# Row tiles of x no longer loaded, and the first query chunks rounded and split

**Profiler page.** One profiled execution on the slowest core, in us unless ns is written; L12 is line 12 of the kernel. 1 busy time (PEld: TensorE's weight loads), 2 busy tenths in 40 slices (PEclk: granted clock), 3 DMA queues, 4 the chain that ended last, 5 costly groups with the idle time before them and its releaser, 6 DMA issues.

```text
span 328.1 us, 5002 instructions; the slowest of 8 cores (324.6 to 328.1 us)
## 1 busy us (share of the span) xinstructions
PE 314.3 (96%) x1775; PEld 240.1 (73%) x1775; DVE 239.6 (73%) x452; ACT 207.9 (63%) x369; POOL 32.4 (10%) x69
## 2 busy tenths in 40 slices
PE   8699899999999999999999999999999999999990
PEld 6377288998887789999995776995456556765840
DVE  2535779764687747476769978866498899989884
ACT  3666456747563545355459583675799999986742
POOL 3004940010010203203000000000000000000000
PEclk9799999999999999999999999999999999999996
DMA  6999890512553563059396999986999999999911
GB/s 138 274 318 328 279 315 12 191 67 64 193 146 110 158 229 113 18 169 322 125 317 234 288 341 317 307 298 213 332 319 318 348 352 337 321 309 329 355 69 32
DMA packets 21653, 76.31 MB, mean 233 GB/s; under 512 B 2427, under 2 KB 2555, under 8 KB 21629
## 3 DMA queue, kind: packets, MB, share of 16 engines
q1 hardware_dynamic: 21549, 75.73, 70.9%
q0 software_dynamic: 80, 0.26, 0.2%
HBM read 75.72 MB, written 0.26 MB: 232 GB/s over the span
## 4 chain that ended last, share of the span: by engine, by line
PE 85%; DMA 9%; DVE 3%; ACT 1%; SPq 1%; issue 0%; ACTq 0%
PE bank L1503 18%; PE bank L1504 18%; PE bank L1505 18%; PE bank L1536 9%; DMA raw<-stream 9%; PE bank L1802 6%; PE bank L1803 5%; PE bank L1547 3%; PE bank L1871 2%; PE bank L1843 1%; PE bank L1610 1%; PE bank L1611 1%; DVE w_l L535 1%; ACT w_h L529 1%; PE bank L1578 1%; PE bank L1577 1%
## 5 line engine op out<-in xcount | busy, mean ns | idle before, releaser
L535 DVE TENSOR_TENSOR w_l<-raw,w_h 128x1024 fp32r<-128x1024 f32 x55 | 66.6, 1228 | 14.2 <-ACT w_h L529 13.9
L529 ACT ACTIVATE w_h<-raw 128x1024 fp32r<-128x1024 f32 x55 | 56.2, 1050 | 4.6 <-DMA raw<-stream 2.8
L535 DVE TENSOR_TENSOR w_l<-more,w_h 128x1024 fp32r<-128x1024 f32 x40 | 47.8, 1220 | 8.3 <-ACT w_h L529 8.0
L529 ACT ACTIVATE w_h<-more 128x1024 fp32r<-128x1024 f32 x40 | 41.1, 1053 | 1.8 <-DMA more<-stream 1.0
L1503 PE MATMUL bank<-w_h,x_l 128*128 128x256 f32 x128 | 37.0, 289 | 0.0
L1505 PE MATMUL bank<-w_h,x_h 128*128 128x256 f32 x128 | 36.2, 283 | 0.0
L1504 PE MATMUL bank<-w_l,x_h 128*128 128x256 f32 x128 | 36.2, 283 | 0.0
L1503 PE MATMUL bank<-w_h,a_l 128*66 128x512 f32 x72 | 33.4, 463 | 0.2 <-DVE a_l L1315 0.2
L1504 PE MATMUL bank<-w_l,a_h 128*66 128x512 f32 x72 | 28.4, 394 | 0.0
L1505 PE MATMUL bank<-w_h,a_h 128*66 128x512 f32 x72 | 28.3, 393 | 0.0
L1503 PE MATMUL bank<-x_h,w_l 128*128 128x512 f32 x64 | 25.8, 404 | 0.0
(11 more groups left out here) (233 smaller groups left out, 714.6 us busy)
## 6 DMA issues: line engine op xcount, KB each, us to landing
raw<-stream SPq DMA_DIRECT2D x77, 512.0 KB, 7.6
more<-stream SPq DMA_DIRECT2D x50, 512.0 KB, 9.4
more_m<-stream SPq DMA_DIRECT2D x12, 512.0 KB, 11.8
raw<-stream SPq DMA_DIRECT2D x6, 256.0 KB, 7.5
cst<-consts SPq DMA_DIRECT2D x1, 364.5 KB, 10.5
h<-own SPq DMA_DIRECT2D x1, 264.0 KB
xot<-own_t SPq DMA_DIRECT2D x1, 264.0 KB, 9.5
k_s<-g_final POOLq DMA_DIRECT2D x1, 256.0 KB, 5.5
```

The costliest lines, as they stand in the source:

```text
L529: nc.scalar.activation(cut_slot(c)[0], entry(r), ACT.Copy).then_inc(rounded, 1)
L535: nc.vector.tensor_tensor(o_l, entry(r), o_h.bitcast(F32), ALU.subtract).then_inc(split, 1)
```

**Timings so far.**

| | before |
|---|---|
| time, median of 2 runs | 330.51 us (329.87 to 331.15) |
| time of the profiled execution | 329.87 us |
| its span, slowest core | 328.1 us (cores 324.6 to 328.1) |
| TensorE matmul busy | 314.3 us (96%) |
| VectorE busy | 239.6 us (73%) |
| ScalarE busy | 207.9 us (63%) |
| GpSimd busy | 32.4 us (10%) |
| DMA | 76.31 MB, mean 233 GB/s |
| chain that ended last | TensorE 85%, DMA 9%, VectorE 3%, ScalarE 1% |

**Computes.**

```python
def rmsnorm(x, g):
    y = xf * lax.rsqrt(jnp.mean(xf * xf, axis=-1, keepdims=True) + EPS)
    return (y * g)

# per layer, x is (1, 512, 1024) float32
h = x
h = h + hybrid_mixer(rmsnorm(h, g_mix), w_in, b_forget, g_fox, g_moba, w_out)
...
# in hybrid_mixer: a is the normalised input
proj = a @ w_in          # q_f, k_f, v_f, f_logit, q_m, k_m, v_m
```

**Change tried.**

- The row tiles `xs` are gone from the stream. ScalarE squares the transposed tiles (`square_x`), GpSimd adds up the eight squares with seven additions, and TensorE sums over partitions with four matmuls against ones (step `XR`), into columns of a PSUM bank. VectorE copies these and works out 1/rms from them, after the third query chunk's split rather than ahead of all steps.
- The first group's four query chunks are not in `DIRECT` any more, so they are rounded and split. The own columns (`xot`) are split ahead of them (step `XO`).
- The fourth key chunk comes behind the query chunks in the stream. Its unit has a bank of its own. `RX` stands behind the query chunks on TensorE. On VectorE and ScalarE, the scaling and splitting of the first three key units stand behind the splits of chunks 3 to 9.
- The own rows and constants are loaded earlier. The matmuls on zeros at the start are 12 of 512 columns and 15 small ones instead of 16 of 512.

```diff
-DIRECT = {kq_chunk("Q", 0, j) for j in range(KT // 2)} | {kq_chunk("Q", 1, j) for j in (2, 3)} | \
+DIRECT = {kq_chunk("Q", 1, j) for j in (2, 3)} | \
          {WO0, WO0 + 2, WQ0 + 5} | {UP0 + 8 * b + kk for b in range(NBLK) for kk in DIRECT_GATES[b]} | \
...
 def ring_order():
-    k3 = kq_chunk("K", 0, 3)
     order = [("xT", 0), ("w", 0)] + [("xT", i) for i in range(1, 4)] + \
-            [("w", 1), ("xs", 0), ("xs", 1), ("w", 2), ("xs", 2), ("xs", 3), ("w", 3), ("w", 4), ("w", k3)]
-    for c in [c for c in range(5, NW) if c != k3]:
+            [("w", 1), ("w", 2), ("w", 3), ("w", 4)]
+    for c in range(5, NW):
         order += {W_IN + 2: [("ms", 0)], W_IN + 3: [("ms", 1)], W_IN + 4: [("mT", 0)], W_IN + 5: [("mT", 1)]}.get(c, [])
...
 W0_PIECE = [2, 6]
-SQUARED = [sum(e[0] in ("xs", "ms") for e in RING[:r + 1]) for r in range(NRING)]
+SQUARED = [sum(e[0] == "ms" for e in RING[:r + 1]) for r in range(NRING)]
 RAW = 6
...
         if g == 0:
-            pe.extend([("K", 0, 1), ("K", 0, 2), ("RX",)] + [("Q", 0, j) for j in range(KT // 2)])
-            ew.extend([("RX",), ("K", 0, 0), ("K", 0, 1), ("KL", 0, 0), ("KL", 0, 1)])
+            pe.extend([("K", 0, 1), ("K", 0, 2), ("XR",)] + [("Q", 0, j) for j in range(KT // 2)] + [("RX",)])
+            ew.append(("XO",))
+            cut_chunk(kq_chunk("Q", 0, 2))
+            ew.append(("XR",))
+            cut_chunk(kq_chunk("Q", 0, 3))
             cut_chunk(kq_chunk("K", 0, 3))
-            ew.append(("K", 0, 2))
             cut_chunk(W_IN - 4)
-            ew.append(("KL", 0, 2))
             cut_chunk(W_IN - 3)
+            ew.extend([("RX",), ("K", 0, 0), ("K", 0, 1), ("KL", 0, 0), ("KL", 0, 1), ("K", 0, 2), ("KL", 0, 2)])
             ew.extend([("C0",), ("QS", 0), ("C1",)])
...
                 cut_chunk(W_IN - 1)
-            if (g, n) == (0, 2):
-                ew.append(("XO",))
         return steps
...
         with in_turn() as sbt:
+            x_sq = sbt("x_sq", [P, KT, SEQ])
+        with in_turn() as sbt:
             m_h, m_l = sbt("m_h", [P, KT, MEM], F32R), sbt("m_l", [P, KT, MEM], F32R)
...
+        def unit_bank(s):
+
+            return SC[0] if s == ("K", 0, NPAIR - 1) else PJ[UPOS[s] % 3]
+
         def entry(r):
...
                 if BEFORE[r] is not None:
-                    if RING[BEFORE[r]][0] in ("xs", "ms"):
+                    if RING[BEFORE[r]][0] == "ms":
                         sp.wait_ge(squared, SQUARED[BEFORE[r]])
...
                         sp.wait_ge(split, SPLITS[BEFORE[r]])
+                        if RING[BEFORE[r]][0] == "xT":
+                            sp.wait_ge(x_squared, 2 * RING[BEFORE[r]][1] + 2)
                     else:
...
                     sp.dma_start(entry(r), stream[r]).then_inc(landed[SLOT[r]], 16)
-                if RING[r] == ("xs", 2):
+                if RING[r] == ("w", 1):
                     sp.dma_start(h[0:TOK, :], own).then_inc(own_landed, 16)
-                if RING[r] == ("xs", 3):
+                if RING[r] == ("w", 2):
+                    sp.dma_start(cst[:, :], const).then_inc(const_landed, 16)
                     sp.dma_start(xot[:, :, :], own_t).then_inc(ownt_landed, 16)
-                    sp.dma_start(cst[:, :], const).then_inc(const_landed, 16)
             for half in range(2):
...
             nc.gpsimd.memset(sel[:, 528:528 + CPACK - 16].bitcast(F32), 0.0).then_inc(zeroed, 1)
+
+            for k in range(1, KT):
+                pool.wait_ge(x_squared, k + 1)
+                if k >= 2:
+                    pool.wait_ge(x_summed, k - 1)
+                nc.gpsimd.tensor_tensor(x_sq[:, 0, :], x_sq[:, 0, :], x_sq[:, k, :], ALU.add).then_inc(x_summed, 1)
...
                         round_w0(k // 3)
+                    for q in {0: (0,), 3: (1, 2), 5: (3,)}.get(k, ()):
+                        square_x(q)
...
                 entry_landed(act, r)
-                s = S_X if name == "xs" else S_MEM
-                if (name, i) == ("xs", 0):
-                    act.wait_ge(cleared, 1)
-                nc.scalar.activation(entry(r), entry(r), ACT.Square, accum_out=ss[:, s, i:i + 1]).then_inc(squared, 1)
+                nc.scalar.activation(entry(r), entry(r), ACT.Square, accum_out=ss[:, S_MEM, i:i + 1]).then_inc(squared, 1)
+
+            def square_x(k):
+
+                nc.scalar.activation(x_sq[:, k, :], entry(RPOS[("xT", k // 2)])[:, k % 2 * SEQ:(k % 2 + 1) * SEQ],
+                                     ACT.Square).then_inc(x_squared, 1)
...
                 round_xt(i)
+            square_x(4)
+            square_x(5)
             round_w(act, 1)
-            square_rows("xs", 0)
-            square_rows("xs", 1)
-            round_w(act, 2)
-            square_rows("xs", 2)
+            square_x(6)
+            square_x(7)
             act.wait_ge(own_landed, 16)
+            act.wait_ge(cleared, 1)
             nc.scalar.activation(junk[0:TOK, :], h[0:TOK, :], ACT.Square, accum_out=ss[0:TOK, S_X, NT:NT + 1])\
               .then_inc(own_squared, 1)
-            square_rows("xs", 3)
+            round_w(act, 2)
             act.wait_ge(z_done, 1)
...
                     dve.wait_ge(pj_free, UPOS[prev] + 1)
-                nc.vector.tensor_tensor(k_s[:, n % 2, 0:w], PJ[u % 3][:, 0:w], r_row[:, at:at + w], ALU.mult)\
+                nc.vector.tensor_tensor(k_s[:, n % 2, 0:w], unit_bank(s)[:, 0:w], r_row[:, at:at + w], ALU.mult)\
                   .then_inc(k_scaled, 1)
...
             cut_w(dve, 2)
-            dve.wait_ge(squared, NT)
-            dve.wait_ge(own_squared, 1)
-            inv_rms(dve, S_X, ss[:, S_X, 0:NT + 1], P, NT + 1, D)
-            spread(S_X, NT)
-            nc.vector.tensor_scalar(r_q[0:TOK, :], rinv(S_X, NT, TOK), -HD ** -0.5, None, ALU.mult).then_inc(rq_ready, 1)
             dve.wait_ge(ownt_landed, 16)
...
                       .then_inc(xo_lo, 1)
+                elif kind == "XR":
+                    dve.wait_ge(x_stat, 1)
+                    nc.vector.tensor_copy(ss[:, S_X, 0:NT], PT[1][:, 0:NT]).then_inc(x_ss, 1)
+                    dve.wait_ge(x_ss, 1)
+                    dve.wait_ge(own_squared, 1)
+                    inv_rms(dve, S_X, ss[:, S_X, 0:NT + 1], P, NT + 1, D)
+                    spread(S_X, NT)
+                    nc.vector.tensor_scalar(r_q[0:TOK, :], rinv(S_X, NT, TOK), -HD ** -0.5, None, ALU.mult)\
+                      .then_inc(rq_ready, 1)
                 elif kind == "MN":
-                    dve.wait_ge(squared, NT + MT)
+                    dve.wait_ge(squared, MT)
                     inv_rms(dve, S_MEM, ss[:, S_MEM, 0:MT], P, MT, D)
...
                 u = UPOS[s]
-                bank_free(u)
-                o = PJ[u % 3]
+                o = unit_bank(s)
+                if o is PJ[u % 3]:
+                    bank_free(u)
                 if s[0] == "K":
...
             pe.wait_ge(zeroed, 2)
-            for _ in range(16):
+            for _ in range(12):
                 nc.tensor.matmul(PJ[1][:, :], c_hl[:, 0:P], c_hl[:, :], start=True, stop=True)
+            for n in (2 * TOK, TOK, OWN):
+                for _ in range(5):
+                    nc.tensor.matmul(PJ[1][:, 0:n], c_hl[:, 0:P], c_hl[:, 0:n], start=True, stop=True)
             pe.wait_ge(wf_lo, 1)
...
                     _, g, j = s
-                    if g == 0:
-                        pe.wait_ge(xo_scaled, 1)
-                    else:
-                        pe.wait_ge(xo_lo, 1)
+                    pe.wait_ge(xo_lo, 1)
+                    if g == 1:
                         pe.wait_ge(lg_done, 4)
                     t_chunk(kq_chunk("Q", g, j), SC[1][0:TOK, :], a1_h, a1_l, 2 * j, 0, KT, xot)
+                elif s[0] == "XR":
+                    pe.wait_ge(const_landed, 16)
+                    pe.wait_ge(x_summed, KT - 1)
+                    for e in range(NT):
+                        last = nc.tensor.matmul(PT[1][:, e:e + 1], x_sq[:, 0, e * P:(e + 1) * P], ones, start=True,
+                                                stop=True)
+                    last.then_inc(x_stat, 1)
                 elif s[0] == "RX":
-                    pe.wait_ge(const_landed, 16)
                     turn_r(NT, 1)
```

More of the change, by code:

```diff
@@ L452, in hymba_layer @@
         squared, own_squared, cleared = sem("squared"), sem("own_squared"), sem("cleared")
+        x_squared, x_summed, x_stat, x_ss = (sem(n) for n in ("x_squared", "x_summed", "x_stat", "x_ss"))
         rms = [sem(f"rms{s}") for s in range(6)]
```

**Estimate beforehand.** TensorE was taken to bound the kernel. A 2.9 us gain less 0.4 us left 2.5 us; about 1 us of waiting and a 0.5 us delay left 1.0 us net: 329.4 us, range 326.8 to 332.0 us.

**Effect.** Run time went up by 1.5%.

The change made the kernel slower: 335.3 us (median) against 330.3 us for the kernel before on the same chip. The ratio is 1.0147, with a 95% interval of 1.0120 to 1.0174. Medians and ratios leave disturbed runs out.

The account below looks back on a forecast made before the run.

Parts of the forecast that it names:

- the upper bound: Top of the predicted range for the whole kernel, 326.8 to 332.0 us, expected to hold the time 8 times in 10.
- net gain of 1.0 us: Whole kernel: what was to remain of 2.5 us after TensorE's wait of about 1 us and a 0.5 us late key chunk.
- TensorE bounds the kernel, and what counts is what its start gains or loses: TensorE, busy 39.97 of 40 us from 240 us on; its time before the value projections near 46 us counts.
- the 2.1 MB less of stream save nothing by themselves: Input stream: dropping 2.1 MB of x rows was to save no time by itself.
- Rounded query chunks and no wait for the stream: 2.9 us gained: First four query chunks on TensorE: 8.5 us including 1.19 us of stream waits was to become 5.5 us, gaining 2.9 us.
- The four matmuls with ones: 0.4 us: TensorE's added matmuls with ones were to cost some 0.4 us, leaving 2.5 us of the gain.
- 1/rms ahead of the fourth query chunk's split: 1 us of waiting: VectorE's root, 3.5 us from its fourth step, precedes that split; TensorE was to wait about 1 us there.
- The second key chunk 0.5 us late, because ScalarE squares: Early in the kernel, ScalarE squares x between its roundings, so this chunk may come 0.5 us late.
- The other side: additions that hit VectorE's splits, 332.5 us: GpSimd's seven additions beside VectorE's first splits might leave TensorE waiting 3 us more; slower by over 2%: chance 0.03.
- three hits of 1 us: Ahead of the key chunks: three clashes of VectorE splits with GpSimd additions, each losing 1 us, TensorE waiting 3 us more.

**Why the prediction was wrong.**

The kernel took 335.3 us, where 329.4 us was forecast and 332.0 us was the upper bound. (330.5 us less the forecast net gain of 1.0 us is 329.5 us; the 0.1 us is of no weight.) The main cause is the seven additions of 128x512 float32 that the change gives to GpSimd. They run beside VectorE's splits of x and of the weights and slow each by about 1 us: four splits took 5.95 us instead of 2.74 us. The change without the additions (1/rms then made from the first 128 features only) took 1.0013 times the kernel before, the whole change 1.0147 times. The additions alone, put into the kernel before, made it 1.0072 times as long. A second, smaller cost is that the steps to 1/rms stand ahead of the fourth query chunk's split. With that chunk left in float32, so that it needs no split, and without the additions, the kernel took 0.9973 times the kernel before.

Point by point:

- **TensorE bounds the kernel, and what counts is what its start gains or loses.** This held. TensorE reached the first scores 5.16 us late (60.04 against 54.88) and the span was 5.4 us longer. That the 2.1 MB less of stream save nothing by themselves was not tried alone.
- **Rounded query chunks and no wait for the stream: 2.9 us gained.** This held on the profiled core. The first three rounded chunks took 4.1 us (34.55 to 38.7), 0.23 us a matmul, and the 1.2 us wait for the stream was gone. With the additions and the wait for the fourth chunk's split taken out, TensorE came from the end of the third key chunk to the value products in 12.6 us, against 14.2 us before. But this wait of 1.2 us was on one core alone; in the medians over the cores it is 12.6 us against 13.5 us, so 1.2 us of the 2.9 us was not there to gain on most cores. On six of them TensorE waited 1.3 to 2.1 us for 1/rms just ahead of this stretch, for which the sum had no term.
- **The four matmuls with ones: 0.4 us.** They took 0.8 us, 33.74 to 34.55.
- **1/rms ahead of the fourth query chunk's split: 1 us of waiting.** The mechanism was right and the size was not. The wait was 2.76 us. One part of the miss is that the root took 5.5 us rather than 4.0 us, beside GpSimd's work on masks. Another is the count itself: it began at the root's fourth step and left out the steps before it and the copy of the sums. Without the additions, on two cores where the root took 3.9 and 4.0 us, TensorE still waited 1.6 and 1.7 us. The clock then fell behind the wait on six of the eight cores, the profiled one among them. TensorE did in 3.4 us (42.42 to 45.78) what takes 1.8 us at full clock: six matmuls at 0.23 us and four transposes that took 0.43 us before. So this step cost over 4 us on this core, not 1 us. With that chunk in float32 and the additions kept, the kernel took 1.0068 times the kernel before.
- **The second key chunk 0.5 us late, because ScalarE squares.** It was 1.9 us late on the profiled cores and 3.0 us in the medians over the cores (21.3 against 18.2 us), and most of this is VectorE's. With the same squarings and no additions the median was 19.4 us. Of the 1.1 us that remain, the squares may be a part: on two cores TensorE waited 0.4 and 0.7 us for the split behind them. By the end of the third key chunk this was gone (30.4 us without the additions, 30.8 us in the kernel before).
- **The other side: additions that hit VectorE's splits, 332.5 us.** This was the mechanism that decided the case, but it stood as an unlikely way out and had no term in the sum. The row it rested on already showed it: two splits in 3.41 us beside GpSimd, one later in 0.68 us. What it did not say is that the later one had GpSimd beside it too, with a different kind of work. The timeline of the kernel before has products of two inputs beside the slow pair, and an operation of one input beside the fast one:

```profile
34.37 1.28 POOL L642 TENSOR_TENSOR dist<-dist,f_mask 128x512 f32<-128x512 f32 x1
35.60 1.72 POOL L643 TENSOR_TENSOR mc_bias<-mc_bias,fc_mask 16x512 f32<-16x512 f32 x1
...
41.91 2.51 POOL L652 TENSOR_SCALAR m_bias<-dist,cst 128x512 f32<-128x512 f32 x1
```

The additions have two inputs. The loss was sized at three hits of 1 us. In fact at least three splits of x, two of weights and the scaling of `xot` were hit, 6.4 us of VectorE's time, of which 2.0 us reached TensorE by the end of the third key chunk.

So the step that failed is the net gain of 1.0 us: it priced the additions at nothing on VectorE, and the wait for the fourth query chunk at 1 us. Added up on the profiled cores, TensorE lost 2.0 us by the end of the third key chunk, then 2.6 us up to the value products (the gains of the rounded chunks already taken off), then 0.55 us up to the scores.

The Trainium skill bears on this in "SBUF — State Buffer", section "Who interferes with whom": a VectorE instruction with two SBUF inputs contends with a GpSimd instruction that reads SBUF, and whichever starts first makes the other wait. The traces agree: the slowed splits have two inputs in SBUF, and a split and an addition together take 1.7 us, about the 0.7 us of the split alone and 1 us more. That the wait is for a port, rather than for something else that both engines use, no run here shows.

What stays open: how much of the 1.3% comes back through the early splits, and how much through the time behind the third key chunk. Without the additions, TensorE's median over the cores was 1.9 us earlier at the start of the second key chunk and at the end of the third than with the whole change, and 5.3 us earlier at the value products, where also the clock did not fall. What decides whether the clock falls behind such a wait was not varied by itself.

**What to carry to other kernels.**

Work given to an idle GpSimd is not free when VectorE is near the critical path: price each two-input GpSimd operation as time taken from VectorE's two-input operations beside it, here about 1 us for each 128x512 float32 addition. (A one-input GpSimd operation beside such splits was itself the one held up here, see below.) If a row of the old profile already shows an operation at twice its usual time beside GpSimd, look at which GpSimd operation it was, and put the loss into the sum once for every operation that will stand beside the new work. Look at all cores before taking a wait of the slowest one as the gain. And where small serial steps are put ahead of a split that TensorE needs, count from the moment their input exists; a wait of a few microseconds can also cost the clock.

**What the runs showed of the hardware.**

- Two-input VectorE operations and GpSimd additions went on in step, one to one. Four 128x512 splits in a row took 5.95 and 5.82 us beside additions (two kernels), and 2.74 us without. In the kernel after, additions start at 16.59, 18.30 and 20.01 us, and VectorE's splits at 16.92, 18.63 and 20.34 us.
- The loss can fall on the other engine. In the kernel after, a GpSimd operation with one input, 128x512, took 1.55 us, and the same operation right behind it 6.31 us beside four splits of weight chunks. The splits took 4.61 us together, no longer than usual:

```profile
39.95 6.31 POOL L666 TENSOR_SCALAR m_bias<-dist,cst 128x512 f32<-128x512 f32 x1
```

- Steps on 128x5 elements, which take 0.17 us, took up to 1.14 us beside GpSimd's work on masks. The longest, an operation of one input, stood beside a GpSimd product of two inputs on 16x512; without the additions, steps of one input took 0.58 and 0.63 us beside a GpSimd operation of one input. The whole root took 5.5 us in the kernel after and 3.8 us with the additions left out and the fourth query chunk in float32.
- ScalarE was not slowed: its roundings of a chunk took 1.04 to 1.06 us everywhere.
- TensorE's granted clock fell to the lower of its two levels (matmuls 0.43 us apart, 1.2 GHz, against 0.23 us at 2.4 GHz) after a wait of 2.76 us in the kernel after and of 2.30 us with the additions alone. It did not fall after one of 2.18 us without the additions, nor on two of the eight cores of the kernel after, which waited 2.78 and 2.81 us at the same place. In the kernel before it fell behind a wait of 2.10 us near 10 us, so the length of a single wait does not decide it in these runs.
